# The two inner RMS norms of a decoder block: turning the raw residual in 32x32 squares and multiplying by the norm's factors as a row

### What does this kernel compute?

```python
def _rmsnorm(x, g):
    y = x * lax.rsqrt(jnp.mean(x * x, axis=-1, keepdims=True) + EPS)
    return y * g

h = _rmsnorm(x, g_ffn1) * (1.0 + sc1) + sh1
x = x + 0.5 * gt1 * _swiglu(h, w1_gate, w1_up, w1_down)
h = _rmsnorm(x, g_mix) * (1.0 + sc2) + sh2        # inner norm 1
x = x + gt2 * _token_mix(h, w_in, w_out)
h = _rmsnorm(x, g_ffn2) * (1.0 + sc3) + sh3       # inner norm 2
x = x + 0.5 * gt3 * _swiglu(h, w2_gate, w2_up, w2_down)
return _rmsnorm(x, g_final)
```

### What was edited?

Three of the four 512-column groups of the residual are no longer transposed by TensorE. As soon as a column group's residual is made, VectorE transposes it raw in 32x32 squares (`turn_x`) into `scratch2`, ScalarE moves the squares to their places in 16 copies (`move_x`) and multiplies by the scale of each feature (`scale_x`). The fourth group is transposed raw by TensorE in eight transposes and scaled out of PSUM (`last_scaled`). The norm's factors are turned into a row that is the same on all partitions by one transpose for each token half (`turn_row`). Then VectorE multiplies by this row out of PSUM (`normed`), ScalarE adds the shift and rounds to the high part (`modulate`), and VectorE makes the low part with one instruction a feature tile (`split_x`). There are 8 units instead of 10; the last two hold both token halves.

```diff
-UNITS = ((0, 0, 2), (0, 2, 2), (0, 4, 4), (1, 0, 2), (1, 2, 2), (1, 4, 4), (0, 8, 4), (1, 8, 4), (0, 12, 4), (1, 12, 4))
+UNITS = ((0, 0, 2), (0, 2, 2), (0, 4, 4), (1, 0, 2), (1, 2, 2), (1, 4, 4), (None, 8, 4), (None, 12, 4))
+TURN_Q = 3
...
         put(c0 + 1, *sums[0][1:3])
-        put(c0 + 2, sums[0][0], sums[0][3], *units("xn", 0, 1), *units("mod", 0, 1, 2))
-        put(c0 + 3, *units("split_x", 0, 1), sums[1][0], *units("split_x", 2), *sums[1][1:], *units("xn", 2, 3),
-            *units("mod", 3, 4, 5))
-        put(c0 + 4, *units("split_x", 3, 4), *units("xn", 4, 5), *units("split_x", 5), *units("xn", 6, 7), *units("mod", 6, 7))
-        put(c0 + 5, *units("split_x", 6, 7), *units("mod", 8))
-        put(c0 + 6, *units("split_x", 8), *units("mod", 9))
-        put(c0 + 7, *units("split_x", 9))
+        put(c0 + 2, sums[0][0], sums[0][3])
+        put(c0 + 3, *units("xn", 0, 1, 2), *units("mod", 0, 1, 2), *units("split_x", 0, 1), sums[1][0], *units("split_x", 2),
+            *sums[1][1:])
+        put(c0 + 4, *units("xn", 3, 4), *units("mod", 3, 4), *units("split_x", 3), *units("xn", 5), *units("mod", 5),
+            *units("split_x", 4, 5), ("last_scaled", n))
+        put(c0 + 5, *units("xn", 6), *units("mod", 6), *units("split_x", 6))
+        put(c0 + 6, *units("xn", 7), *units("mod", 7), *units("split_x", 7))
...
+                    if n < 3:
+                        put(e, ("turn_x", (n, g.column)))
+                        for r, later in enumerate((1, 2, 4, 5)):
+                            put(e + later, ("move_x", (n, g.column, r)))
+                        put(e + 6, ("scale_x", (n, g.column)))
...
+            def move_x(n, q, r):
+                i = TURN_Q * (n - 1) + q
+                if r == 0:
+                    act.wait_ge(x_squared, i + 1)
+                squares_of = s2[:, :].rearrange("p (t m r c) -> p m t r c", t=2, m=4, r=4)
+                rows = columns_turned(q)[32 * r:32 * r + 32].rearrange("p m (t q c) -> p m t q c", t=2, q=4)
+                for b in range(4):
+                    ins = nc.scalar.copy(rows[:, :, :, b, :], squares_of[32 * b:32 * b + 32, :, :, r, :])
+                if r == 3:
+                    ins.then_inc(x_moved, 1)
+            def scale_x(n, q):
+                act.wait_ge(scl_ready, SLICES + n)
+                act.wait_ge(x_moved, TURN_Q * (n - 1) + q + 1)
+                for i in range(4):
+                    x, k = columns_turned(q)[:, i, :], 4 * q + i
+                    ins = nc.scalar.activation(x, x, ACT.Copy, scale=scl[:, k:k + 1])
+                ins.then_inc(x_scaled, 1)
+            def last_scaled(n):
+                act.wait_ge(last_turned, n)
+                for i in range(4):
+                    k = 4 * TURN_Q + i
+                    ins = nc.scalar.activation(columns_turned(TURN_Q)[:, i, :], last_tiles()[:, i, :], ACT.Copy, scale=scl[:, k:k + 1])
+                ins.then_inc(x_scaled, 1)
             def modulate(m):
...
+                act.wait_ge(xn_ready, xn_count(n, u))
                 for i in range(tiles):
-                    ins = nc.scalar.activation(plain_unit(u)[:, i * P:i * P + P], turned(u)[:, i * P:i * P + P], ACT.Identity,
-                                               scale=scl[:, k:k + 1], bias=ada[:, 3 * n * DT + k:3 * n * DT + k + 1])
-                ins.then_inc(mod_f32, 1)
+                    k = 3 * n * DT + k0 + i
+                    ins = nc.scalar.activation(unit_hi(u, i), unit_lo(u, i, xcol), ACT.Identity, bias=ada[:, k:k + 1])
+                ins.then_inc(mod_hi, 1)
...
+            def turn_x(n, q):
+                dve.wait_ge(res_step, 2 * (RES_AT[n] + q) + 2)
+                if (n, q) != (1, 0):
+                    dve.wait_ge(x_moved, TURN_Q * (n - 1) + q)
+                nc.vector.transpose(s2[:, :].rearrange("p (t m) -> p t m", t=2), xs[:, :, GW * q:GW * q + GW]).then_inc(x_squared, 1)
             def normed(m):
...
-                nc.vector.tensor_scalar(xn_buf(t, q), xs[:, t, GW * q:GW * q + GW], rinv[:, t:t + 1], None,
-                                        ALU.mult).then_inc(xn_ready, 1)
+                dve.wait_ge(row_done, 2 * (n - 1) + (1 if t == 0 else 2))
+                dve.wait_ge(x_scaled, 4 * (n - 1) + k // 4 + 1)
+                x = xcol[:, k:k + tiles, T + tokens.start:T + tokens.stop]
+                row = ps[:, 4, tokens].unsqueeze(1).to_broadcast([P, tiles, tokens.stop - tokens.start])
+                nc.vector.tensor_tensor(x, x, row, ALU.mult).then_inc(xn_ready, 1)
             def split_x(m):
...
-                dve.wait_ge(mod_f32, unit_count(m))
-                then(nc.vector.tensor_copy(hi, y))
-                nc.vector.tensor_tensor(lo, y, hi.bitcast(F32), ALU.subtract).then_inc(mod_ready, 1)
+                dve.wait_ge(mod_hi, hi_count(n, u))
+                for i in range(tiles):
+                    k = 3 * n * DT + k0 + i
+                    ins = nc.vector.scalar_tensor_tensor(out=unit_lo(u, i, xsp), in0=unit_lo(u, i, xcol), scalar=ada[:, k:k + 1],
+                                                         in1=unit_hi(u, i).bitcast(F32), op0=ALU.add, op1=ALU.subtract)
+                ins.then_inc(mod_ready, 1)
...
+            def turn_row(n, t):
+                pe.wait_ge(rinv_ready, 2 * n + t)
+                nc.tensor.transpose(ps[:, 4, t * P:t * P + P], rinv[:, t:t + 1].to_broadcast([P, P]), ident).then_inc(row_done, 1)
+            def turn_last(n):
+                pe.wait_ge(res_step, 2 * (RES_AT[n] + TURN_Q) + 2)
+                for i in range(4):
+                    for t in range(2):
+                        k = 4 * TURN_Q + i
+                        ins = nc.tensor.transpose(last_tiles()[:, i, t * P:t * P + P], xs[:, t, k * P:k * P + P], ident)
+                ins.then_inc(last_turned, 1)
...
(tail, second token half)
-                        if t == 1 and i == g.count - 1 and n < 3:
-                            for u in range(3):
-                                turn_unit(n, u)
+                        turns = (lambda: turn_row(n, 0)) if t == 1 and i == g.count - TAIL + 1 and n < 3 else None
(head; the turns run after the chunk's first k-tile)
-                        for u in ({2: (3, 4), 3: (5,)} if t == 0 else {0: (6,), 1: (7,), 2: (8,), 3: (9,)}).get(i, ()):
-                            turn_unit(n, u)
+                        turns = (lambda: turn_second(n)) if (t, i) == (0, 2) else None
(chunks behind the head)
-                        pe.wait_ge(mod_ready, unit_count((norm, 7 if i == TAIL else NU - 1)))
+                        pe.wait_ge(mod_ready, unit_count((norm, NU - 2 if i == TAIL else NU - 1)))
```

More of the change, by code:

```diff
@@ L124 @@
 WARM = 20
-QUARTERS = ((0, 0), (0, 1), (1, 0), (1, 1), (0, 2), (1, 2), (0, 3), (1, 3))
-UNITS = ((0, 0, 2), (0, 2, 2), (0, 4, 4), (1, 0, 2), (1, 2, 2), (1, 4, 4), (0, 8, 4), (1, 8, 4), (0, 12, 4), (1, 12, 4))
+BOTH = slice(0, T)
+HALVES = (slice(0, P), slice(P, T))
+UNITS = ((0, 0, 2), (0, 2, 2), (0, 4, 4), (1, 0, 2), (1, 2, 2), (1, 4, 4), (None, 8, 4), (None, 12, 4))
 NU = len(UNITS)
-FREED = {q: max(i for i, (t, k, _) in enumerate(UNITS) if QUARTERS.index((t, k // 4)) == q - 4) + 1 for q in range(4, 8)}
+TURN_Q = 3
 QK_AT = [MARKS["in"] + c for c in (24, 29, 33, 41)]
@@ L200, in schedule @@
     for n in (1, 2):
-        put(NORM_AT[n] - 4, ("mod_scale", n))
+        put(NORM_AT[n] - 34, ("mod_scale", n))
     res = 0
@@ L360, in build @@
         sb("stationary", [P, HID_BYTES // 4])
+        split_at = (nc.sbuf_base + 31) // 32 * 32
         xsp = sb("x_split", [P, DT, 2 * T], F32R)
@@ L402, in build @@
         proj_r = nc.alloc_sbuf_tensor_at("projections_split", [P, MIX_IN // P, T], F32R, offset=low)
+        xcol = nc.alloc_sbuf_tensor_at("x_columns", [P, DT, 2 * T], F32, offset=split_at)
         ada_early = nc.alloc_sbuf_tensor_at("ada_early", [P, EARLY, D], F32, offset=low)
@@ L459, in build @@
         mod_ready = sem("mod_ready")
+        x_squared = sem("x_squared")
+        x_moved = sem("x_moved")
+        x_scaled = sem("x_scaled")
+        row_done = sem("row_done")
+        last_turned = sem("last_turned")
         dve_step = sem("dve_step")
@@ L539, in xn_buf, with xn_count, hi_count, unit_tokens @@
             return scaled(q)[:, t * GW:t * GW + GW]
[L541 to L559, removed]
+        def xn_count(n, u):
+            return 4 + NU * (n - 1) + u + 1
+        def hi_count(n, u):
+            return SLICES - 2 + NU * (n - 1) + u + 1
+        def unit_tokens(u):
+            t = UNITS[u][0]
+            return BOTH if t is None else HALVES[t]
+        def unit_hi(u, i):
+            tokens = unit_tokens(u)
+            return xsp[:, UNITS[u][1] + i, tokens]
+        def unit_lo(u, i, buf):
+            tokens = unit_tokens(u)
+            return buf[:, UNITS[u][1] + i, T + tokens.start:T + tokens.stop]
+        def columns_turned(q):
+            return xcol[:, 4 * q:4 * q + 4, T:2 * T]
+        def last_tiles():
+            return by_tile(6, 4)
         def plain(j):
```

(46 more changed lines are left out.)

### Where does the old version spend its time?

One profiled execution on the slowest core, in us unless ns is written; L12 is line 12 of the kernel. 1 busy time (PEld: TensorE's weight loads), 2 busy tenths in 40 slices (PEclk: granted clock), 3 DMA queues, 4 the chain that ended last, 5 costly groups with the idle time before them and its releaser, 6 DMA issues.

```text
span 1855.6 us, 21360 instructions
## 1 busy us (share of the span) xinstructions
PE 1832.9 (99%) x8196; PEld 1518.1 (82%) x8196; DVE 1338.4 (72%) x1380; ACT 1033.6 (56%) x1415; POOL 0.2 (0%) x4
## 2 busy tenths in 40 slices
PE   6999999999999999999999999999999999999998
PEld 5888888888888888888888888888888888888887
DVE  7998988888888887777765777777755554555565
ACT  6557776334565644658564546555555335555544
POOL 0000000000000000000000000000000000000000
PEclk9999999999999999999999999999999999999999
DMA  9998989999998998686464575777666666556664
GB/s 388 414 415 339 340 344 378 388 352 348 351 350 332 358 355 283 253 333 225 143 200 151 195 249 214 272 283 283 262 216 193 193 193 193 194 191 217 196 193 143
DMA packets 118470, 506.64 MB, mean 273 GB/s; under 512 B 13792, under 2 KB 14048, under 8 KB 99040
## 3 DMA queue, kind: packets, MB, share of 16 engines
q1 hardware_dynamic: 118080, 504.94, 75.0%
q10 hardware_dynamic: 288, 0.33, 0.1%
HBM read 503.10 MB, written 2.12 MB: 272 GB/s over the span
## 4 chain that ended last, share of the span: by engine, by line
PE 94%; ACT 2%; DMA 1%; DVE 1%; issue 1%; SPq 0%; ACTq 0%; DVEq 0%
PE banks L1248 31%; PE banks L1250 31%; PE banks L1249 31%; DMA w_raw<-w_chunks 1%; DVE scratch L950 1%; ACT w_hi L688 1%; ACT scratch L718 1%; DMA residual<-x_t 0%; DVE w_lo L938 0%; PE banks L1295 0%; ACT scratch L801 0%; PE banks L1306 0%; PE banks L1323 0%; PE banks L1335 0%; PE banks L1314 0%
## 5 line engine op out<-in xcount | busy, mean ns | idle before, releaser
L688 ACT CAST w_hi<-w_raw 128x1024 fp32r<-128x1024 f32 x652 | 684.8, 1052 | 758.7 <-PE banks L1250 659.2
L938 DVE TENSOR_TENSOR w_lo<-w_raw,w_hi 128x1024 fp32r<-128x1024 f32 x652 | 791.4, 1221 | 411.1 <-ACT w_hi L688 410.2
L1248 PE MATMUL banks<-w_hi,x_split 128*128 128x512 f32 x1776 | 695.2, 391 | 3.1 <-DVE x_split L1082 1.6
L1250 PE MATMUL banks<-w_hi,x_split 128*128 128x512 f32 x1776 | 691.3, 389 | 0.0
L1249 PE MATMUL banks<-w_lo,x_split 128*128 128x512 f32 x1776 | 691.0, 389 | 0.0
L1248 PEld LDWEIGHTS banks<-w_hi,x_split 128*128 128x128 f32 x1776 | 333.4, 188 | 74.5 <-issue 3.1
L1250 PEld LDWEIGHTS banks<-w_hi,x_split 128*128 128x128 f32 x1776 | 333.3, 188 | 69.5
L1249 PEld LDWEIGHTS banks<-w_lo,x_split 128*128 128x128 f32 x1776 | 333.4, 188 | 68.7
L1248 PE MATMUL banks<-w_hi,hidden 128*128 128x512 f32 (+1 forms) x712 | 275.4, 387 | 0.0
L1249 PE MATMUL banks<-w_lo,hidden 128*128 128x512 f32 (+1 forms) x712 | 275.3, 387 | 0.0
L1250 PE MATMUL banks<-w_hi,hidden 128*128 128x512 f32 (+1 forms) x712 | 275.3, 387 | 0.0
(11 more groups left out here) (140 smaller groups left out, 662.8 us busy)
## 6 DMA issues: line engine op xcount, KB each, us to landing
w_raw<-w_chunks SPq DMA_DIRECT2D x656, 512.0 KB, 4.4
ada_raw<-w_ada_tiles SPq DMA_DIRECT2D x102, 1024.0 KB, 6.9
ada_early<-w_ada_tiles SPq DMA_DIRECT2D x32, 1024.0 KB, 8.9
ada_raw_low<-w_ada_tiles SPq DMA_DIRECT2D x10, 1024.0 KB, 7.0
gate_row<-gate_rows SPq DMA_DIRECT2D x3, 1024.0 KB, 6.7
residual<-x_t SPq DMA_DIRECT2D x2, 1024.0 KB, 7.9
out_t<-residual SPq DMA_DIRECT2D x7, 256.0 KB, 2.6
table<-tables SPq DMA_DIRECT2D x1, 1664.0 KB, 11.3
```

The source lines that it names most:

```text
L688: nc.scalar.copy(w_parts(c)[0], raw[:, c % RING, :]).then_inc(hi_ready, 1)
L938: nc.vector.tensor_tensor(lo, raw[:, c % RING, :], hi.bitcast(F32), ALU.subtract).then_inc(lo_ready, 1)
L1248: nc.tensor.matmul(o, x_hi, hi, start=(first and k == k0), stop=False, skip_group_check=True)
L1250: ins = nc.tensor.matmul(o, x_lo, hi, start=False, stop=(last and k == k0 + KC - 1), skip_group_check=True)
```

### What were the times without the change?

| | |
|---|---|
| time, median of 3 runs | 1857.52 us (1857.25 to 1857.62) |
| span of the profiled execution | 1855.6 us |
| TensorE matmul busy | 1832.9 us (99%) |
| VectorE busy | 1338.4 us (72%) |
| ScalarE busy | 1033.6 us (56%) |
| share of TensorE in the chain that ended last | 94% |
| fp32 transposes at the inner norms (L1295) | 64, busy 9.3 us, one 272 ns |
| scale and shift at the inner norms (L801) | 64 of 128x128, one 480 ns |
| low part of x (L1092) | 20, 424 to 694 ns |

### What was expected?

TensorE was taken to set the time around both inner norms, waiting on a VectorE-ScalarE chain. Despite fewer transposes, losses of 1.7 us (first norm) and 2.4 us (second) gave 1857.5 + 4.1 = 1861.6 us, range 1855.5 to 1865.0.

### What happened to the run time?

Change in run time: +0.57%.

The changed kernel takes 1868.33 us (1867.22 to 1869.82, 4 runs) beside 1857.57 us for the kernel before: a ratio of 1.0057, 95% interval 1.0045 to 1.0069, slower by 10.8 us. The forecast was 1861.6 us: slower, as it came, but by 4.1 us, and the time lies above its range.

The account below looks back on a forecast made before the run.

Parts of the forecast that it names:

- TensorE's wait for the first row of factors: First factor's transpose, second half of the last group: due about 742.4, reciprocal ends 743.3, so TensorE waits 1 us.
- VectorE's idle time through ScalarE's shifts: After the second reciprocal: VectorE idles through four 256-column shifts, about 1.7 us per unit for the last two, 0.8 before.
- the copies of the third column group: Second norm: third group's moves and scaling, about 3 us of ScalarE, run just ahead of the squares, delaying the root 0.7 us.
- Fewer transposes: Both inner norms: 22 of 32 transposes leave each, saving 2.5 us per norm, 5 us in all, if nothing else waits.
- 1.7 us forecast: First norm: net loss of 1.7 us, from the late low part of the chunk behind the last unit.
- this low part: Chunk behind the first norm's last unit: low part begins at 767.5 instead of 763.3, ends 768.7; TensorE started it at 767.0.
- 2.4 us forecast: Second norm: 2.4 us lost, with the root delayed an estimated 0.7 us by the third group's moves and scaling.

### Why was the prediction wrong?

**The main cause of the 10.8 us.** The change turned the end of each norm into a chain in which VectorE and ScalarE wait for each other in program order, and TensorE, which before had nearly no wait there, waits for that chain. Two places make the loss. First, the last two units (pieces of the normed x of four feature tiles each): multiply on VectorE, shift on ScalarE, split on VectorE, one behind the other, so that VectorE was idle for 2.13 and 1.84 us, and TensorE waited 2.92 us (2.63 in the second norm) at the fifth chunk of the next group, the first that reads these units. With only the order of these units changed the kernel took 1860.35 us instead of 1868.33. Second, in the second norm ScalarE's copies of the third column group stand ahead of the rounding of the weights to their high parts, and what the norm's factor needs stands behind that. With these 16 copies replaced by one, which leaves out putting the squares in their places, the kernel took 1864.56 us; with both edits 1856.46 us, when the kernel before took 1858.06.

**What held.** The forecast named the direction, and of the mechanisms TensorE's wait for the first row of factors, VectorE's idle time through ScalarE's shifts, and the copies of the third column group as what makes the second norm worse. Fewer transposes were to save 2.5 us a norm: with both chains loosened each norm was about 1.0 us shorter although 1.3 to 1.4 us for the factor's row were still waited, 2.3 us together. The first row's wait was put at 1 us and was 1.36. The idle time through four 256-column shifts was put at 1.7 us a unit and was 2.13 and 1.84.

**The first norm was undersized: 1.7 us forecast, 3.4 measured.** The forecast looked at the seventh chunk of the group behind the norm, whose low part VectorE makes after the last split: this low part was to begin at 767.5 us, and TensorE to lose 1.7 us there. It began at 768.44, and TensorE started the chunk at 769.81 instead of 767.00: 2.8 us, or 3.3 counted from its start into the norm, which was 0.45 us earlier than before. The term that was too small is VectorE's idle time while ScalarE shifts. The forecast had 4.2 us of it (0.8 and twice 1.7); it was 5.3 us (0.49, 0.88, 2.13 and 1.84). Besides, the second factor came at 750.34 instead of 750.00, and the rest of the chain was 0.5 us shorter than the forecast had it. Of the idle time, 0.49 us lay at an earlier unit that the forecast did not count, and at the last two units it counted the shifts alone: the first of them took 1.71 us, but began only at 759.34, 0.39 us after the end of the multiply that it waits for (757.73 plus 1.22).

**The second norm was the larger miss: 2.4 us forecast, 7.6 us measured.** The forecast let the copies and the scaling of the third column group delay only ScalarE's squares, and through them the root, "by an estimated 0.7 us". The delay took another way. Counted from the first chunk of the norm's tail, the sixth chunk's high part began at 1123.89 us behind the copies, VectorE's low part of it ended near 1126.2, and the residual from which the squares are taken stood behind it in VectorE's queue, from 1126.11. TensorE waited 3.72 us for the row, not the 1.7 that the forecast implies (1 in the first norm and 0.7 more). With the copies replaced by one, the wait was 1.38 us and the loss in this norm 3.1 us, so 4.4 of the 7.6 went with the copies. What failed is the step that followed the copies on ScalarE only: VectorE runs its program in order, so its wait for one late high part also delayed the residual, which needed nothing from the copies.

**A term that the forecast did not have: TensorE's clock.** Behind the waits of 3.72 and 2.92 us the next twelve and six matmuls started 0.43 us apart instead of 0.23, and behind the one of 2.63 us the same came after six at full speed; the granted clock of such a stretch was 0.50, which is the lower of its two levels, 1.2 and 2.4 GHz. Behind the wait of 1.36 us they started 0.23 us apart. The Trainium skill, "TensorE: Matmul & The Clock Gate", section "What's actually happening", says that an idle array falls to 1.2 GHz; the trace agrees for the three longer waits, with a granted clock of 0.50 behind them. With these waits filled by transposes the clock stayed at 1.00, and yet the kernel took 1868.3 us. Behind the fifth chunk the slow matmuls cost nothing of their own, since with the full clock TensorE waited 1.3 us longer for VectorE two chunks later. Behind the row of the second norm they did cost: the residual of the second token half is made from their sums, VectorE waited 1.59 us for it, and the second factor came 9.1 us behind the first; with the full clock there was no such wait, and it came 7.1 us behind. By the trace that is 1.6 us, as TensorE fell behind the kernel before by 5.93 instead of 7.56 us over that norm. The times, whose intervals are over 4 us wide, do not resolve it. To count every slow matmul as a loss, 4.4 us in all, would be wrong.

Together: 3.4 us for the first norm and 7.6 for the second, 0.45 in the token mixing between them, less 0.45 at the start, is the 10.9 us of the profiled span.

### What carries over to other kernels?

When work is taken from the engine that sets the time and given to two others, write down the new order of each of those queues and the latest time at which the first engine needs each result; work that fits in sum can still come too late when two engines pass a unit back and forth. Start the next unit on the first engine before finishing the last one: here that alone brought the time from 1868.33 to 1860.35 us. And look at what stands behind a delayed operand in the same queue, not only at what uses it.

### What did the runs show of the hardware?

28 and 22 transposes of 128 x 128, about 0.1 us each, put into waits of 3.7 and 2.6 to 2.9 us, kept TensorE's granted clock at 1.00 through the wait and behind it, with 0.98, 0.51 and 0.21 us left idle; without them it was 0.50 behind the wait (in the shortest, after six matmuls at full speed). A half clock did not always lengthen the kernel: where another engine's chain set the next start, the 1.3 us that the full clock gave came back as a wait of 1.29 us.
